# Differences of cumulative logs in place of masked logs in a state space mixer, chunk-end products on ScalarE, and moved evictions in attention

## The edit

The chunk-wise decays are no longer products of masked logs. Once, in the middle of hin(1), eight products make the cumulative logs of all chunks, ScalarE and VectorE split them into high and low parts (CUM), and eight transfers lay them out as rows (CUR) beside rows of a negated identity; ScalarE also prepares a choice matrix (SEL) and a diagonal mask (IDH, NGH). "ssm sc" and "ssm D" are then float32r products of 512 columns over these. GpSimd's two functions go away; ScalarE makes the chunk-end products in 16 operations between two pairs of weight parts. On VectorE, weight parts move into the chain for dt, one tile of rotate(3) moves ahead of the loop, and the first update of the sample state behind the values. In the attention phase, the latent norm's sums are made on 32 rows each and spread by products, the rotary keys are copied by ScalarE in six parts, the copies of keys and values are divided between ScalarE and VectorE, and ScalarE copies the last two blocks of sample probabilities.

The diff without placements and most semaphores:

```diff
...
     EM = at("ssm_weights", [P, SH, P], REGION + 66560)
-    LM = at("ssm_masked_log", [P, SH, P], REGION + 74752)
+    CUR = at("ssm_cum_rows", [P, SH * P], REGION + 74752, F32R)
+    CUM = at("ssm_cum", [P, NTT, P], ZONE + 25088, F32R)
...
     CS = at("ssm_c_decayed", [P, 8, P], REGION + 87040)
-    LAW = at("ssm_log_wide", [P, 8, 2, 64], REGION + 91136)
+    SEL = at("ssm_row_choice", [64, NTT, 192], REGION + 91136, F32R)
+    IDH = at("identity_high", [P, P], REGION + 94208, F32R)
+    NGH = at("negative_high", [P, P], REGION + 94720, F32R)
...
                 nc.tensor.matmul(PS[:, b + g, 0:P], BC[rows, 0, tok], BC[rows, 1, tok], start=True, stop=True)
-            pe.wait_ge(law_done, c + 1)
-            for h8 in range(8):
-                mm = nc.tensor.matmul(PS[:, b + 2 + h8 // 4, (h8 % 4) * P:(h8 % 4 + 1) * P], LAW[:, h8].rearrange("p g s -> p (g s)"),
-                                      UPTO, start=True, stop=True)
+            pe.wait_ge(cur_loaded, 16 * 2 * NTT)
+            for half in range(2):
+                for g in range(2):
+                    mm = nc.tensor.matmul(PS[:, b + 2 + half, :], SEL[:, c, 64 - 64 * g:192 - 64 * g],
+                                          CUR[0:64, 1024 * g + 512 * half:1024 * g + 512 * half + 512],
+                                          start=g == 0, stop=g == 1)
...
             acquire(pe, step)
-            pe.wait_ge(l_done, c + 1)
-            b = bank0(step)
-            for h in range(SH):
-                mm = nc.tensor.matmul(PS[:, b + h // 4, (h % 4) * P:(h % 4 + 1) * P], LM[:, h, :], UPTO,
-                                      start=True, stop=True)
+            b = bank0(step)
+            for q in range(4):
+                nc.tensor.matmul(PS[:, b + q, :], CUM[:, c, :], CUR[:, q * 512:(q + 1) * 512], start=True, stop=False)
+            for q in range(4):
+                mm = nc.tensor.matmul(PS[:, b + q, :].rearrange("p (h i) -> p h i", h=4), NGH[:],
+                                      IDH[:].unsqueeze(1).broadcast_to([P, 4, P]), start=False, stop=True)
             mm.then_inc(full(step), 1)
+
+        def cumulative_logs(k):
+            if k != 4:
+                return
+            wait_free(pe, "ssm xT0")
+            pe.wait_ge(dt_done, 1)
+            b = bank0("ssm xT0")
+            for c in range(NTT):
+                for q in (2, 3):
+                    mm = nc.tensor.matmul(PS[32 * q:32 * q + 32, b, c * P:(c + 1) * P],
+                                          LA[:, c:c + 2, :].rearrange("p c h -> p (c h)"), UPTO, start=True, stop=True)
+            mm.then_inc(cum_full, 1)
...
         x_tokens(0)
-        hin(1)
+        hin(1, before_k=cumulative_logs)
+        pe.wait_ge(cum_read, 1)
...
-        def masked_logs(c):
+        def chunk_end(c):
             if c:
-                wait_full(act, ("ssm D", c - 1))
+                wait_full(act, ("ssm y", c - 1))
+            else:
+                act.wait_ge(xr_loaded, 16 * 24)
             for h in range(SH):
-                ins = nc.scalar.activation(LM[:, h, :], AFTER, ACT.Copy, scale=LA[:, c, h:h + 1])
-            ins.then_inc(l_done, 1)
+                own = slice(h * SHD, (h + 1) * SHD)
+                ins = nc.scalar.activation(XEND[:, own], XTOK[:, c, own], ACT.Copy,
+                                           scale=DEX[:, 0, c * SH + h:c * SH + h + 1])
+            ins.then_inc(xend_done, 1)
+
+        def choices():
+            eye = lambda r0, r1, c0, n, w: IDENT[r0:r1, c0:c0 + n].unsqueeze(2).broadcast_to([r1 - r0, n, w])
+            for r0, r1, c0 in ((0, 96, 64), (96, P, 96)):
+                nc.scalar.activation(CUR[r0:r1, :].rearrange("p (h i) -> p h i", h=SH), eye(r0, r1, c0, SH, P), ACT.Copy,
+                                     scale=-1.0)
+            for z in (0, P):
+                nc.scalar.activation(SEL[:, :, z:z + 64], eye(0, 64, 64, NTT, 64), ACT.Copy)
+            for r in (0, 32):
+                nc.scalar.activation(SEL[r:r + 32, :, 64:P], eye(r, r + 32, r, NTT, 64), ACT.Copy)
+            nc.scalar.activation(IDH[:], IDENT, ACT.Copy)
+            nc.scalar.activation(NGH[:], NEGM, ACT.Copy)
+
+        def cum_highs():
+            act.wait_ge(cum_place_free, 1)
+            act.wait_ge(scv_done, 1)
+            for r in (0, 32):
+                nc.scalar.activation(CUM[r:r + 32], IDENT[r:r + 32, r:r + NTT].unsqueeze(2).broadcast_to([32, NTT, P]), ACT.Copy)
+            act.wait_ge(cum_full, 1)
+            nc.scalar.activation(CUM[64:P].rearrange("p c i -> p (c i)"), PS[64:P, bank0("ssm xT0"), :],
+                                 ACT.Copy).then_inc(cum_high, 1)
...
         conv_group(19)
+        a.splits(2)
...
         nc.scalar.activation(DX[:, 0, :], LA[:, 4, :], ACT.Exp).then_inc(dx_done, 1)
-        a.splits(2)
...
             a.splits(2)
+            if g == 1:
+                cum_highs()
...
             if g == 0:
-                masked_logs(0)
+                choices()
...
             a.splits(2)
-            if c < NTT - 1:
-                masked_logs(c + 1)
+            chunk_end(c)
...
-        def rotate(g):
+        def rotate(g, tiles=range(2)):
             wait_free(dve, ("hin", g))
-            for m in range(2):
+            for m in tiles:
...
             link(nc.vector.scalar_tensor_tensor(DH[:], DH[:], 1.0 / k, DS2[:], ALU.add, ALU.mult))
+            if k == 11:
+                a.splits(1)
         link(nc.vector.scalar_tensor_tensor(DH[:], DH[:], 1.0, DS_[:], ALU.add, ALU.mult))
+        a.splits(1)
...
                                 IDENT[0:NS, 0:NS].unsqueeze(2).broadcast_to([NS, NS, SH]), ALU.mult).then_inc(dx_done, 1)
-        a.splits(2)
...
             a.splits(2)
+            if g == 1:
+                dve.wait_ge(cum_high, 1)
+                nc.vector.tensor_tensor(CUM[96:P].rearrange("p c i -> p (c i)"), PS[96:P, bank0("ssm xT0"), :],
+                                        CUM[96:P].rearrange("p c i -> p (c i)").bitcast(F32), ALU.subtract).then_inc(cum_read, 1)
...
+        def state_decay(k):
+            dve.wait_ge(sss_loaded, 16 * (k + 1))
+            s = SSS[:].rearrange("p b (h d) -> p (b h) d", d=SHD)
+            link(nc.vector.tensor_tensor(s, s, DECB[:, 32 * k:32 * k + 32].unsqueeze(2).broadcast_to([P, 32, SHD]), ALU.mult))
+
...
         a.splits(2)
+        rotate(3, (0,))
...
                 nc.vector.tensor_tensor(em, em, SM[:, g:g + 1, :].broadcast_to([P, 8, P]), ALU.mult).then_inc(m_done, 1)
-            if c % 2 == 0:
-                dve.wait_ge(sss_loaded, 16 * (k + 1))
-                s = SSS[:].rearrange("p b (h d) -> p (b h) d", d=SHD)
-                link(nc.vector.tensor_tensor(s, s, DECB[:, 32 * k:32 * k + 32].unsqueeze(2).broadcast_to([P, 32, SHD]), ALU.mult))
             if c == 0:
-                rotate(3)
+                rotate(3, (1,))
+            if c == 2:
+                state_decay(1)
...
             a.splits(2)
+            if c == 0:
+                state_decay(0)
...
-        def chunk_logs(c):
-            if c:
-                wait_full(pool, ("ssm sc", c - 1))
-            nc.gpsimd.tensor_copy(LAW[:], LA[:, c, :].rearrange("p (g h) -> p h g", g=2).unsqueeze(3)
-                                  .broadcast_to([P, 8, 2, 64])).then_inc(law_done, 1)
-
-        def chunk_end(c):
-            if c:
-                wait_full(pool, ("ssm y", c - 1))
-            nc.gpsimd.tensor_tensor(XEND[:].rearrange("p (h d) -> p h d", d=SHD),
-                                    XTOK[:, c, :].rearrange("p (h d) -> p h d", d=SHD),
-                                    DEX[:, 0, c * SH:(c + 1) * SH].unsqueeze(2).broadcast_to([P, SH, SHD]),
-                                    ALU.mult).then_inc(xend_done, 1)
-
...
         pool.dma_start(SN[:], io["ret_sin"]).then_inc(loaded, 16)
-        pool.wait_ge(dt_done, 1)
-        chunk_logs(0)
...
         pool.wait_ge(convs_done, XBC + 1)
+        pool.sem_inc(cum_place_free, 1)
         pool.dma_start(SSS[:], io["state_ssm"][:, 0:4]).then_inc(sss_loaded, 16)
+        pool.wait_ge(cum_read, 1)
+        for c in range(NTT):
+            for part in range(2):
+                pool.dma_start(CUR[32 * part + c:32 * part + c + 1, :],
+                               CUM[64 + 32 * part:64 + 32 * part + SH, c, :]).then_inc(cur_loaded, 16)
...
             sample_rows(XR, (XH8, XL8, XH8), xr_loaded, 3 * g, slice(None), slice(512 * g, 512 * g + 512))
-        pool.wait_ge(xr_loaded, 16 * 24)
-        chunk_end(0)
-        chunk_logs(1)
-        chunk_end(1)
...
         pool.dma_start(io["ssm_s"][:, 0:4], SSS[:]).then_inc(sss_stored, 16)
-        chunk_logs(2)
-        chunk_end(2)
...
         pool.dma_start(SSS[:], io["state_ssm"][:, 4:8]).then_inc(sss_loaded, 16)
-        chunk_logs(3)
-        chunk_end(3)
...
         pool.dma_start(io["ssm_s"][:, 4:8], SSS[:]).then_inc(sss_stored, 16)
+        wait_full(pool, ("ssm D", 3))
...
     SA, SB = PS[:, bank0(("att S", 1)) + 3, :], PS[:, bank0(("att TO", 0)) + 3, :]
```

(118 more changed lines are left out.)

## The program it belongs to

```python
dt = jax.nn.softplus(dt_raw.astype(f32) + dt_bias.astype(f32))
a = -jnp.exp(a_log.astype(f32))
y, ssm_s = chunked_decay_recurrence(cm, bm, xs * dt[..., None], dt * a, ssm_s0)
...
q_nope, q_rope = ...            # (rms_norm(cq) @ w_uq), rope
ckv = rms_norm(ckv, kv_norm_w)
k_nope = jnp.einsum('bsc,chd->bshd', ckv, w_uk)
v = jnp.einsum('bsc,chv->bshv', ckv, w_uv)
```

## Baseline

| | before |
|---|---|
| median of 3 runs | 2332.46 us (2331.43 to 2333.15) |
| the profiled execution, its span | 2330.95 us, 2329.3 us |
| TensorE matmul busy | 2285.4 us (98%) |
| VectorE, ScalarE, GpSimd busy | 1131.7 us (49%), 788.6 us (34%), 179.1 us (8%) |
| mean granted clock of TensorE | 0.993 of full speed |

### Profiler output for the unedited kernel

How to read it: one execution, slowest core, us unless ns; L and a number is a source line. 1 busy time by engine, 2 the same in 40 slices (tenths; PEclk the granted TensorE clock), 3 DMA queues, 4 the chain that set the end, 5 groups by cost and what they waited for, 6 DMA issues and landing times.

```text
span 2329.3 us, 49235 instructions
## 1 busy us (share of the span) xinstructions
PE 2285.4 (98%) x19762; PEld 2216.8 (95%) x19762; DVE 1131.7 (49%) x1777; ACT 788.6 (34%) x1396; POOL 179.1 (8%) x240
## 2 busy tenths in 40 slices
PE   9999999998999999999999999999999999999998
PEld 9999999997888999999999999999987789999997
DVE  4444334766545544444334444433657655444433
ACT  4332233553324433223333233233324334222322
POOL 0000001021100010000010000001213511000000
PEclk9999999999999999999999999999999999999999
DMA  4333333232343333333333233333446823333333
GB/s 144 90 90 90 100 100 111 76 101 78 94 145 109 90 91 86 96 90 90 100 100 91 90 91 94 99 100 98 133 168 203 278 92 91 93 96 92 93 102 105
DMA packets 119618, 249.46 MB, mean 107 GB/s; under 512 B 15232, under 2 KB 15376, under 8 KB 118144
## 3 DMA queue, kind: packets, MB, share of 16 engines
q1 hardware_dynamic: 105552, 193.05, 28.1%
q0 software_dynamic: 13792, 54.43, 6.8%
q10 hardware_dynamic: 144, 0.09, 0.0%
HBM read 237.30 MB, written 9.95 MB: 106 GB/s over the span
## 4 chain that ended last, share of the span: by engine, by line
PE 72%; DVE 3%; ACT 0%; issue 0%; DVEq 0%; ACTq 0%
PE psum L355 62%; PE psum L2255 2%; PE psum L2300 1%; PE psum L2292 1%; PE psum L1127 1%; PE psum L2224 1%; DVE w_low L333 1%; PE psum L2198 1%; PE psum L2348 1%; PE psum L2242 0%; PE psum L1051 0%; PE psum L1114 0%; PE psum L1041 0%; DVE keys L2561 0%; PE psum L999 0%
## 5 line engine op out<-in xcount | busy, mean ns | idle before, releaser
L333 DVE TENSOR_TENSOR w_low<-w_raw,w_high 128x512 fp32r<-128x512 f32 x718 | 517.2, 739 | 642.0 <-ACT w_high L327 641.4
L355 PE MATMUL psum<-x_high,w_high 128*128 128x260 f32 x3840 | 774.1, 283 | 8.2 <-DVE w_low L333 5.3
L355 PE MATMUL psum<-x_low,w_high 128*128 128x260 f32 x3840 | 770.7, 282 | 0.0
L355 PE MATMUL psum<-x_high,w_low 128*128 128x260 f32 x3840 | 769.3, 282 | 0.0
L355 PEld LDWEIGHTS psum<-x_high,w_high 128*128 128x128 f32 x3840 | 589.0, 188 | 13.5 <-issue 4.5
L355 PEld LDWEIGHTS psum<-x_low,w_high 128*128 128x128 f32 x3840 | 592.1, 189 | 0.0
L355 PEld LDWEIGHTS psum<-x_high,w_low 128*128 128x128 f32 x3840 | 590.9, 188 | 0.0
L327 ACT ACTIVATE w_high<-w_raw 128x512 fp32r<-128x512 f32 x718 | 433.2, 623 | 450.6 <-PE psum L355 436.2
L355 PE MATMUL psum<-hidden_high,w_low 128*128 128x260 f32 x1408 | 284.0, 283 | 0.0
L355 PE MATMUL psum<-hidden_high,w_high 128*128 128x260 f32 x1408 | 282.9, 282 | 0.0
L355 PE MATMUL psum<-hidden_low,w_high 128*128 128x260 f32 x1408 | 282.9, 282 | 0.0
(11 more groups left out here) (383 smaller groups left out, 1758.9 us busy)
## 6 DMA issues: line engine op xcount, KB each, us to landing
w_raw<-in_weights_dram SPq DMA_DIRECT2D x720, 256.0 KB, 2.7
cache_pages<-in_cache_pages_dram POOLq DMA_DIRECT2D x128, 272.0 KB, 4.2
ret_sample_state<-in_state_ret_dram POOLq DMA_DIRECT2D x2, 2048.0 KB, 8.3
out_ret_s_dram<-ret_sample_state POOLq DMA_DIRECT2D x2, 2048.0 KB, 6.6
out_y_dram<-residual SPq DMA_DIRECT2D x8, 260.0 KB, 2.2
ssm_sample_state<-in_state_ssm_dram POOLq DMA_DIRECT2D x2, 1024.0 KB, 5.4
out_ssm_s_dram<-ssm_sample_state POOLq DMA_DIRECT2D x2, 1024.0 KB, 4.4
residual<-in_x_dram SPq DMA_DIRECT2D x3, 520.0 KB, 6.9
```

The costliest lines, as they stand in the source:

```text
L333: nc.vector.tensor_tensor(WL[:, slot, :], WRAW[:, slot, :], WH[:, slot, :].bitcast(F32), ALU.subtract).then_inc(w_split, 1)
L355: mm = nc.tensor.matmul(PS[:, b0 + 2 * m + half, 0:cols], w, x[:, half * cols:(half + 1) * cols], start=start, stop=stop)
```

## On the chip

Run time stayed within half a per cent, down by 0.37%.

| | before | after |
|---|---|---|
| median of 7 runs | 2331.43 us (2329.39 to 2333.32) | 2321.99 us (2317.38 to 2326.30) |
| ratio to before, 95% interval | | 0.9963 (0.9952 to 0.9973) |
| span of the profiled execution | 2329.3 us | 2322.8 us |
| TensorE matmul busy | 2285.4 us | 2278.3 us |
| mean granted clock | 0.993 | 0.990 |

What follows compares the result with a forecast made beforehand. The prediction took the kernel to be bound by TensorE, busy for 98% of the span. Its terms, 12 - 2 + 4 + 3 - 1 + 3.5, summed to 19.5 us gained, so 2313 us, range 2304 to 2322.

Steps and rivals of the forecast that it cites:

- TensorE bounds the kernel: Whole kernel: TensorE busy for 98% of the span at nearly full clock, so its own work and its waits count.
- The decays' 27.0 us of products become 11.5, and 12 of the 15.5 us saved count as gain: Decays of the four chunks: 24 float32 products become 48 shorter float32r ones of 11.5 us; 12 us counted as gained.
- The deduction of 3.5 us for such waits: Even chunks' decays: banks still come from VectorE's sample state update, so only 12 of 15.5 us saved were counted.
- The cumulative logs cost 2 us: Middle of hin(1): the eight small added products of the cumulative logs were to cost 2 us.
- Of the 6.3 us ahead of the first outer product, 4 are gained, since state decay and addition then stand in front of the second chunk's decays: Wait ahead of the first outer product: shrinks through earlier rotation and later state decay; 4 us gained.
- The two splits in the chain for dt gain 3 us: VectorE's chain for dt: with two splits inside, TensorE's 3.1 us wait for low weight parts shrinks; 3 us gained.
- ScalarE's end products cost 1 us in the first chunk: Chunk 0: the 16 end products replacing masked logs wait for the sample rows' transfers; 1 us lost.
- The attention phase gains 3.5 us: Attention: norm 5.4 to about 2.5 us, root wait costs 1.5, divided copies give 2; 3.5 us gained.

## Looking back

### Why the forecast gain was double the measured one

The main cause: on TensorE the shorter decays were worth next to nothing in time (0.9 us of 12 counted), because in three of four chunks their start is set by PSUM banks that VectorE or ScalarE still read out, and in the traced execution TensorE ran at half clock behind these waits; and the new step for the cumulative logs brought one more such wait. Four runs show it. With the cumulative logs placed three k tiles later, their bank was free, the wait of 2.97 us and the 0.50 clock behind it went, and the kernel took 2315.36 instead of 2321.99 us. In the second chunk, the stretch from its scores to its values in the traces fell from 21.8 to 18.6 us when VectorE's decay of the sample state was moved ahead of the chunks, and to 15.4 us when its addition to that state was cut to an eighth as well; with this cut the kernel took 2310.34 us, 6.4 less than with the moves of the logs and the decay alone. The same cut in the kernel before left that stretch no shorter (19.8, then 20.3 us) and gave 2.0 us in all, with an interval that holds no change (ratio 0.9983 to 1.0003). That the first chunk's decays wait for ScalarE is read from a row of the trace alone (2.13 us); no run removed it. The gain that was measured, 9.4 us, came by the medians for over half from the attention phase: the old kernel with the new attention alone took 2325.74 us, 5.3 us less (2.6 to 7.0).

Step by step, what the prediction said and what the runs showed:

- *TensorE bounds the kernel.* Right: its matrix products were busy for 98% of the span before and after (2285.4 and 2278.3 us).
- *The decays' 27.0 us of products become 11.5, and 12 of the 15.5 us saved count as gain.* This step failed, and it is the largest. From the start of a chunk's scores to the start of its values (which hold the same matrix product of some 12 us in both kernels) the four chunks took 18.8 + 19.8 + 17.4 + 19.1 = 75.1 us before and 18.5 + 21.8 + 15.4 + 18.6 = 74.3 us after: 0.9 us gained (75.15 - 74.27). At equal clock the shorter products were worth 2.0 us in the third chunk, the only one whose bank was free: four times that is 8 us, an estimate. The rest of the 12 lay in old rows that were not taken at full clock, at which the new products were priced: the second chunk's 3.8 + 4.1 us stood behind a wait of 6.3 us and the fourth's 3.4 + 4.1 behind one of 1.3 us, with a clock of 0.50 from 543 to 547 us and 0.61 from 591 to 595 us, where the third chunk, undisturbed, had 2.05 + 3.74. That rest comes only if no wait stands in front of the new products either. Instead the saved time turned into waiting: 2.13, 4.44 and 2.12 us ahead of three chunks' decays, 8.7 in all against 1.1. With all four chunks at the third's 15.4 us the gain would have been some 13 us, an estimate too, so it was the banks that withheld the 12. The deduction of 3.5 us for such waits had the right mechanism and less than half the size.
- *The cumulative logs cost 2 us.* Wrong: 6.7 us, from one turning of x to the next. The products took 1.9; no step of the sum asked when their bank would be free. VectorE started to read the turned x out of it only at 477.83 us, behind other work, so that TensorE waited 2.97 us, and the clock was 0.50 for the 6 us from 480 to 486 us.
- *Of the 6.3 us ahead of the first outer product, 4 are gained, since state decay and addition then stand in front of the second chunk's decays.* Right in mechanism and nearly in size: from the first chunk's state product to the second chunk's scores 11.1 us became 4.3, 6.8 gained, and the second chunk gave 2.0 back (counted in the four chunks' times above). With the state decay moved ahead of the loop, the wait ahead of the second chunk's decays fell from 4.44 to 2.11 us.
- *The two splits in the chain for dt gain 3 us.* They gained 2.1, in part by luck. The wait of 3.11 us became one of 2.17 us on a later weight part, and the first turning of x starts at 469.76 instead of 471.90 us. The clock went the same way: 0.60 from 458 to 462 us behind the old wait, 1.00 from 463 to 467 us behind the new one. With the cumulative logs placed later it was 0.70 from 463 to 467 us, behind a wait of 2.16 us, and the turning started at 471.33 us, 0.6 us earlier than before.
- *ScalarE's end products cost 1 us in the first chunk.* They cost none: no wait stands ahead of the chunk's state products.
- *The attention phase gains 3.5 us.* It gained 5.3 by itself (interval 2.6 to 7.0, from its ratio of 0.9970 to 0.9989). The wait for the norm's root was 2.4 us instead of the 1.5 that were counted, and the norm with its spread came to 1.9 + 1.3 = 3.2 us instead of about 2.5. But two waits of TensorE went that the sum did not have, 1.2 us for the old norm's read-out and 1.4 us ahead of the product of the sample queries, so that from the norm to that product 2.7 us were gained and not 1.4. Behind it 2.8 us were gained instead of 2, with 1.4 ahead of the first product of keys and queries and two waits of 1.04 us for copies of the sample probabilities gone.

Forecast 19.5, the two failed terms 12 to 0.9 and -2 to -6.7 take 15.8 us off it. The outer product's wait (6.8 against 4), the end products (0 against -1) and the attention (5.3 against 3.5) give 5.6 back and the dt chain takes 0.9: 8.4 us, near the measured 9.4. How near is partly luck: the mixer's terms are those of one execution each, that of the changed kernel 2.5 us over its median, and the attention's is a median.

What stays open: how much of the 6.4 us in the run with the shortened addition is the wait, how much the clock and how much VectorE's lighter load. The times of the kernel that it is compared with fall in two pairs, 2314.07 and 2314.78 us at a mean clock of 0.994 and 2318.72 and 2319.83 at 0.991; under the first pair it is some 4 us. Why the fourth chunk's decays still ran at half clock in that run, behind a wait of 0.25 us and one of 1.35 us ahead of its scores, is open too. And moving the logs and the state decay together measured no faster than the logs alone (2316.76 and 2315.36 us), with a spread of 4 to 6 us in each.

### What to carry to other kernels

Before a shorter product is counted as a gain, look at what releases its output bank: if another engine does, the product's time becomes waiting time, and the read-out is what has to move. A small step that is put into the middle of a dense stream should find its bank free at that point: the same eight products of the cumulative logs cost 6.7 us in one place and 1.2 us three k tiles later. And check at which clock a row was taken before pricing it by its busy time.

### What was not expected of the hardware

TensorE's clock made a wait cost more than its length: after 2.97 us of waiting the next 6 us ran at 0.50. In such a stretch a product of 512 columns starts every 0.47 us instead of every 0.26. Whether a wait of about 2.1 us does this varied between executions: ahead of the first chunk's decays 2.13 us were followed by 0.47 us per product in the traced execution of the changed kernel and by 0.26 us in that of the kernel with the cumulative logs later. And full clock did not always shorten the chunk: in the second of these executions the next matrix product waited 1.09 us for VectorE, and the chunk took 18.4 us from scores to values, against 18.5 at half clock. The run times of the changed kernel follow the mean granted clock: 2324.3 to 2326.3 us in the three runs at 0.990, 2321.5 to 2322.0 us in the three at 0.993, 2317.4 us in the one at 0.995. That is a spread of 9 us, as much as the whole gain; the kernel before spread over 3.9 us in its seven runs.
